# Front of an attention and conv encoder: query weights by heads, key weights side by side, one load queue in order, 11 warm products

## The edit

Load order and queue: the four early loads of ScalarE go to SyncE, so that all loads but the last store's stand on one queue, in the order of use. The early key weights of heads 0 and 1 are packed side by side, so that one instruction rounds both and one subtracts. The value weights come and are split in four pieces of two slabs instead of two of four. The query weights of heads 0 to 5 come head by head, each as soon as the squares in its slab have been added; before, they came in two groups of four and two. The own tokens for the queries are scaled from the slabs on chip (`gain_own`), in between the squares; the copy `XO`, which the residual needs, is loaded later. Head 1's keys are copied to `Kb[1]` and crossed into `acc_all`, without waiting for head 0's rotation, and are rotated before the first query group. The warm products are 11 instead of 14.

```diff
-X_SPLIT = 2
-WK_FIRST = X_SPLIT * P
...
+WK_FIRST, WK_SECOND, WK_MID = P, 2 * P, 4 * P
+WV_PIECE = 2
+
+L_WK = KT
+L_X = L_WK + 2 * WK_FIRST
...
+L_MORE = (N_LEAD, N_LEAD + 2 * P, N_LEAD + 6 * P)
...
-PE_WARM = 14
+PE_WARM = 11
...
+        Wk_both = at("Wk_both", [P, 2, 2, D], o_wk, F32R)
+        Wkr_both = at("Wkr_both", [P, 2, 2, D], o_wk)
+        Wkh, Wkl = ([Wk_both[:, s, part, :] for s in range(2)] for part in range(2))
+        Wkr = [Wkr_both[:, s, 1, :] for s in range(2)]
...
-        lead_wk = [lead[:, c:c + WK_FIRST] for c in (L_WK, 0)]
+        more = at("more", [P, L_MORE[2] - L_MORE[0]], o_v + 16 * K)
+        early_wk = (lead[:, L_WK:L_X], more[:, 0:2 * P], more[:, 2 * P:6 * P])
...
+                sp.dma_start(Xr[:, kt, :], x_in[kt]).then_inc(x_landed[kt][0], 16)
 
             def swap_k(h):
                 sp.wait_ge(k_copied, h + 1)
+                if h == 1:
+                    sp.wait_ge(sums_done, 1)
+                whole, crossed = (Kb[1], acc_all) if h == 1 else (rot[0], rot[1])
                 for q in range(4):
                     o, i = slice(32 * q, 32 * q + 32), slice(32 * (q ^ 1), 32 * (q ^ 1) + 32)
-                    sp.dma_start(rot[1][o, :], rot[0][i, :]).then_inc(k_swapped, 16)
+                    sp.dma_start(crossed[o, :], whole[i, :]).then_inc(k1_swapped if h == 1 else k_swapped, 16)
...
-                for i in range(2):
-                    kts = slice(4 * i, 4 * i + 4)
+                for i in range(KT // WV_PIECE):
+                    kts = slice(WV_PIECE * i, WV_PIECE * (i + 1))
                     sp.dma_start(Wvr[:, kts, :], wv_in[b, :, kts, :]).then_inc(wv_landed[i], 16)
 
-            sp.dma_start(lead[:, L_GAIN:L_X + HALF], lead_in[:, L_GAIN:L_X + HALF]).then_inc(lead_landed, 16)
-            sp.dma_start(lead[:, 0:L_GAIN], lead_in[:, 0:L_GAIN]).then_inc(wk_first_landed, 16)
-            sp.dma_start(Xr[:, 1, HALF:S], x_in[1, :, HALF:S]).then_inc(x_landed[1][1], 16)
+            sp.dma_start(lead[:, 0:L_X + HALF], lead_in[:, 0:L_X + HALF]).then_inc(lead_landed, 16)
+            sp.dma_start(lead[:, L_X + HALF:N_LEAD], lead_in[:, L_X + HALF:N_LEAD]).then_inc(x_landed[0][1], 16)
+            sp.dma_start(more[:, 0:2 * P], lead_in[:, L_MORE[0]:L_MORE[1]]).then_inc(wk_second_landed, 16)
+            load_x(1)
+            sp.dma_start(more[:, 2 * P:6 * P], lead_in[:, L_MORE[1]:L_MORE[2]]).then_inc(wk_mid_landed, 16)
             load_x(2)
             load_x(3)
             for h in range(2):
                 load_wk_late(h)
             for kt in range(4, KT):
                 load_x(kt)
-            sp.dma_start(par[:, 0:C_FFN], params_in[:, 0:C_FFN]).then_inc(gains_in, 16)
             load_wv(0)
             sp.dma_start(con[:, :], consts_in).then_inc(con_in, 16)
             sp.dma_start(pos_land[:, :], positions.partition_broadcast(P)).then_inc(pos_in, 16)
-            sp.dma_start(XO[:, :, :], x_in[:, :, 0:W].rearrange("k p n -> p k n")).then_inc(xo_in, 16)
+            sp.wait_ge(early_lo, 3)
+            sp.dma_start(V[:, 0:4, HALF:D], wq_in[:, Q_IN_X:HEADS, :].rearrange("p h (a n) -> p (h a) n", n=HALF)
+                         ).then_inc(wq_landed[Q_IN_X], 16)
+            for h in range(Q_IN_X):
+                sp.wait_ge(sq_added, h + 2)
+                sp.dma_start(Xr[:, 2 + h, :], wq_in[:, h, :]).then_inc(wq_landed[h], 16)
             sp.dma_start(lams[:, 0:4 * HD], lams_in.partition_broadcast(P)).then_inc(lam_in, 16)
-            sp.dma_start(V[:, 0:4, HALF:D], wq_in[:, Q_IN_X:HEADS, :].rearrange("p h (a n) -> p (h a) n", n=HALF)
-                         ).then_inc(wq_landed[2], 16)
-            sp.dma_start(par[:, C_FFN:N_PARAM], params_in[:, C_FFN:N_PARAM]).then_inc(par_in, 16)
             swap_k(0)
-            for i, (h0, h1) in enumerate(Q_GROUPS[0:2]):
-                sp.wait_ge(sq_added, (5, 7)[i])
-                sp.dma_start(Xr[:, 2 + h0:2 + h1, :], wq_in[:, h0:h1, :]).then_inc(wq_landed[i], 16)
...
                 if h == 1:
+                    swap_k(1)
+                    sp.dma_start(par[:, :], params_in).then_inc(par_in, 16)
                     swap_q(0)
-                    swap_k(1)
...
+                if h == 2:
+                    sp.dma_start(XO[:, :, :], x_in[:, :, 0:W].rearrange("k p n -> p k n")).then_inc(xo_in, 16)
...
             def first_k(h, kt):
 
-                if kt == 0:
-                    pe.wait_ge(wk_first_hi, h + 1)
-                elif kt == X_SPLIT:
-                    pe.wait_ge(wk_mid_hi, h + 1)
-                    pe.wait_ge(wk_mid_lo, h + 1)
-                elif kt == WK_MID // P:
-                    pe.wait_ge(wk_hi, h + 1)
-                    pe.wait_ge(wk_lo_early, h + 1)
+                if kt in EARLY_AT:
+                    i = EARLY_AT.index(kt)
+                    pe.wait_ge(early_hi if i < 2 else later_hi, i % 2 + 1)
+                    if kt:
+                        pe.wait_ge(early_lo, EARLY_AT.index(kt) + 1)
...
-                    if t == 0 and kt % 4 == 0:
-                        pe.wait_ge(wv_hi, 2 * b + kt // 4 + 1)
-                        pe.wait_ge(wv_lo[kt // 4], b + 1)
+                    if t == 0 and kt % WV_PIECE == 0:
+                        pe.wait_ge(wv_hi, (KT * b + kt) // WV_PIECE + 1)
+                        pe.wait_ge(wv_lo[kt // WV_PIECE], b + 1)
...
-                for i, (h0, _) in enumerate(Q_GROUPS):
-                    if h == h0:
-                        pe.wait_ge(wq_landed[i], 16)
+                pe.wait_ge(wq_landed[min(h, Q_IN_X)], 16)
...
             def square(kt):
                 act.wait_ge(x_lo, 2 * kt + 2)
+                act.wait_ge(xgo_made, kt + 1)
                 act.activation(Xr[:, kt, :], raw_x(kt, slice(0, S)), ACT.Square).then_inc(sq_made, 1)
...
                 act.wait_ge(k_proj, h + 1)
-                wait(act, k_made, h)
-                act.activation(rot[0][:, :], src, ACT.Copy).then_inc(k_copied, 1)
-
-            act.dma_start(lead[:, L_X + HALF:N_LEAD], lead_in[:, L_X + HALF:N_LEAD]).then_inc(x_landed[0][1], 16)
-            act.dma_start(Xr[:, 1, 0:HALF], x_in[1, :, 0:HALF]).then_inc(x_landed[1][0], 16)
-            for h in range(2):
-                act.dma_start(Wkr[h][:, WK_FIRST:WK_MID], wk_in[h, :, WK_FIRST:WK_MID]).then_inc(wk_mid_landed[h], 16)
+                if h > 1:
+                    act.wait_ge(k_made, h)
+                act.activation(Kb[1][:, :] if h == 1 else rot[0][:, :], src, ACT.Copy).then_inc(k_copied, 1)
+
...
-            def round_wk(c, landed, made):
-                for h in range(2):
-                    act.wait_ge(landed[h], 16)
-                    act.activation(Wkh[h][:, c], Wkr[h][:, c], ACT.Copy).then_inc(made, 1)
+            def gain_own(kt):
+                act.activation(YQ[:, kt, :], raw_x(kt, slice(0, W)), ACT.Copy, scale=gcol_first(kt)).then_inc(xgo_made, 1)
 
             round_x(0)
             round_x(1)
-            round_wk(slice(WK_FIRST, WK_MID), wk_mid_landed, wk_mid_hi)
+            act.wait_ge(wk_mid_landed, 16)
+            act.activation(Wk_both[:, :, 0, WK_SECOND:WK_MID], early_wk[2].rearrange("p (h n) -> p h n", h=2), ACT.Copy
+                           ).then_inc(later_hi, 1)
             round_x(2)
             round_x(3)
-            round_wk(slice(WK_MID, D), wk_landed, wk_hi)
-            for kt in range(4, KT - 1):
+            for h in range(2):
+                act.wait_ge(wk_landed[h], 16)
+            act.activation(Wk_both[:, :, 0, WK_MID:D], Wkr_both[:, :, 1, WK_MID:D], ACT.Copy).then_inc(later_hi, 1)
+            for kt in range(4, KT):
                 round_x(kt)
+                gain_own(kt - 4)
                 square(kt - 4)
-            round_x(KT - 1)
-            square(3)
-            round_wv(0, 0)
-            square(4)
-            round_wv(0, 1)
-            for kt in range(5, KT):
+            for i in range(KT // WV_PIECE):
+                round_wv(0, i)
+            for kt in range(4, KT):
+                gain_own(kt)
                 square(kt)
-            act.wait_ge(gains_in, 16)
-            act.wait_ge(xo_in, 16)
-            for kt in range(KT):
-                act.activation(YQ[:, kt, :], XO[:, kt, :], ACT.Copy, scale=gcol(0, kt)).then_inc(xgo_made, 1)
-
             swap_k(0)
+            swap_k(1)
             act.wait_ge(sums_done, 1)
             act.activation(R_all, PS[:, 6 * HALF:8 * HALF], ACT.Ln, bias=epsb[:, 0:1], scale=1.0 / D
                            ).then_inc(ln_done, 1)
@@ -934,9 +928,10 @@
                                ACT.Copy).then_inc(q_copied, 1)
 
             act.preload_act_table_set("trig_and_small")
+            act.wait_ge(tab, 9)
+            act.activation(cos_r[:, :], cos_r[:, :], ACT.Sin).then_inc(sin_done, 1)
             act.wait_ge(tab, 10)
             act.activation(sin_r[:, :], sin_r[:, :], ACT.Sin).then_inc(sin_done, 1)
-            act.activation(cos_r[:, :], cos_r[:, :], ACT.Sin).then_inc(sin_done, 1)
```

(167 more changed lines are left out.)

## What the kernel has to compute

```python
def rms_norm(x, g):
    y = x * rsqrt(mean(x * x, axis=-1) + 1e-5)
    return y * g

# x is 1 x 1024 x 1024; layer 0:
h = rms_norm(x, attn_norm_g)
q, k, v = split(h @ w_qkv, 3)                # 8 heads, two 64-wide halves each
q, k = rotary(q) * 64 ** -0.5, rotary(k)
p = softmax(q @ k.T)                         # per half-head, over all 1024 tokens
o = (p[0] - lam * p[1]) @ v                  # lam from four 64-vectors
x = x + (rms_norm(o, subln_g) * 0.8) @ w_o
x = x + conv_ffn(rms_norm(x, ffn_norm_g[0]))
# layer 1: x = x + short_conv(...), x = x + conv_ffn(...); out = rms_norm(x, final_norm_g)
```

## Where the time went without the edit

| what | value |
|---|---|
| time, median of 3 | 568.2 us |
| time of the profiled execution | 554.79 us |
| its span on the slowest core | 553.0 us |
| TensorE busy | 541.9 us (98%) |
| VectorE / ScalarE busy | 336.4 / 210.8 us |
| chain that ended last: TensorE / DMA | 89% / 7% |
| idle before the first query product | 3.57 us |
| granted TensorE clock, 48 to 52 / 52 to 56 / 56 to 60 / 60 to 70 us | 1.00 / 0.75 / 0.82 / 1.00 |
| rate of DMA, 16 to 28 us | 310 to 349 GB/s |

### Its profile

How to read it: one execution, slowest core, us unless ns; L and a number is a source line. 1 busy time by engine, 2 the same in 40 slices (tenths; PEclk the granted TensorE clock), 3 DMA queues, 4 the chain that set the end, 5 groups by cost and what they waited for, 6 DMA issues and landing times.

```text
span 553.0 us, 9536 instructions; the slowest of 8 cores (546.3 to 553.0 us)
## 1 busy us (share of the span) xinstructions
PE 541.9 (98%) x3906; PEld 499.6 (90%) x3906; DVE 336.4 (61%) x679; ACT 210.8 (38%) x361; POOL 20.6 (4%) x52
## 2 busy tenths in 40 slices
PE   9997999999999999999999999999999999999996
PEld 7785988888898888899999999999999999999884
DVE  3888576999989999642555554000333165588871
ACT  3975322434432324233533332002001254466661
POOL 0000000000000000004000000111000300000000
PEclk9999999999999999999999999999999999999999
DMA  8978410221520131089999999999999999744670
GB/s 203 325 195 252 123 49 13 64 77 42 187 78 1 38 92 63 0 260 328 345 337 341 339 338 322 354 335 342 322 341 334 300 292 293 224 138 144 208 239 38
DMA packets 21435, 114.98 MB, mean 208 GB/s; under 512 B 2832, under 2 KB 5008, under 8 KB 12176
## 3 DMA queue, kind: packets, MB, share of 16 engines
q1 hardware_dynamic: 20672, 113.33, 63.7%
q10 hardware_dynamic: 720, 1.05, 0.8%
HBM read 109.10 MB, written 0.52 MB: 198 GB/s over the span
## 4 chain that ended last, share of the span: by engine, by line
PE 89%; DMA 7%; SPq 2%; ACT 1%; issue 0%; DVE 0%; ACTq 0%; DVEq 0%
PE PS L729 37%; PE PS L546 13%; PE PS L482 12%; PE PS L708 10%; DMA XO<-x 5%; PE PS L642 3%; PE PS L574 3%; PE PS L597 3%; PE PS L665 3%; DMA Xr<-wq 2%; PE PS L768 2%; PE PS L767 2%; PE PS L766 2%; SPq L387 1%; ACT YQ L884 0%; SPq L393 0%
## 5 line engine op out<-in xcount | busy, mean ns | idle before, releaser
L729 PE MATMUL PS<-XG,ring 128*128 128x134 f32 (+2 forms) x1792 | 203.6, 275 | 0.0
L729 PEld LDWEIGHTS PS<-XG,ring 128*128 128x128 f32 x1792 | 203.1, 190 | 0.0
L1006 ACT ACTIVATE T<-raw,par 128x132 f32<-128x132 f32 (+1 forms) x88 | 42.9, 494 | 53.4 <-DVE raw L1306 52.5
L1306 DVE TENSOR_TENSOR raw<-PS,Rm 128x134 f32<-128x134 f32 (+1 forms) x88 | 25.4, 294 | 59.5 <-PE PS L729 44.9
L1318 DVE SCALAR_TENSOR_TENSOR T<-raw,par,T 128x132 f32<-128x132 f32 (+1 forms) x176 | 54.0, 350 | 5.4 <-ACT T L1006 1.6
L708 PE MATMUL PS<-H,ring 128*128 128x132 f32 (+1 forms) x480 | 54.2, 276 | 0.0
L708 PEld LDWEIGHTS PS<-H,ring 128*128 128x128 f32 x480 | 54.0, 190 | 0.0
L546 PE MATMUL PS<-Wvh,XGh 128*128 128x512 f32 x128 | 51.4, 401 | 0.0
L546 PE MATMUL PS<-Wvh,XGl 128*128 128x512 f32 x128 | 49.9, 390 | 0.0
L546 PE MATMUL PS<-Wvl,XGh 128*128 128x512 f32 x128 | 49.9, 390 | 0.0
L482 PE MATMUL PS<-XGh,Wkh 128*128 128x512 f32 x128 | 42.9, 396 | 0.9 <-ACT XGh L857 0.9
(11 more groups left out here) (135 smaller groups left out, 678.2 us busy)
## 6 DMA issues: line engine op xcount, KB each, us to landing
ring<-up SPq DMA_DIRECT2D x44, 1024.0 KB, 23.1
ring<-cin SPq DMA_DIRECT2D x8, 1536.0 KB, 36.3
ring<-down SPq DMA_DIRECT2D x8, 1408.0 KB, 27.7
ring<-rows SPq DMA_DIRECT2D x22, 512.0 KB, 4.2
Wvr<-wv SPq DMA_DIRECT2D x4, 1024.0 KB, 13.2
rot<-rot SPq DMA_DIRECT2D x32, 128.0 KB, 2.3
Xr<-x SPq DMA_DIRECT2D x6, 512.0 KB, 13.3
Wkr<-wk SPq DMA_DIRECT2D x6, 512.0 KB, 3.5
```

Of the source, the lines that this page charges most:

```text
L729: ins = pe.matmul(bank(b)[:, 0:W - 2 * s], ring[u % SLOTS][:, c:c + P], XG[:, kt, own(s)], start=kt == 0, stop=kt == KT - 1)
L1006: act.activation(T[p % 2][kind][:, 0:n - 2], raw[p % 2][kind][:, 1:n - 1], ACT.Identity, bias=ffn_col(l, p, kind, 3), scale=ffn_col(l, p, ...
L1306: dve.tensor_tensor(raw[p % 2][kind][:, 0:n], bank(2 + 2 * (p % 3) + kind)[:, 0:n], Rm[:, own(s)], ALU.mult).then_inc(raw_made, 1)
```

## A guess before measuring

The prediction took TensorE as the bound, fed at the front by a chain of loads and not idle later. Query wait 3.6, slow records 1.3 and value start 1.4 sum to 6.3 us, giving 561.9 us, range 559.0 to 565.0.

## On the chip

The kernel now needs 0.54% less time.

The changed kernel took 0.9946 of the time before, 95% interval 0.9929 to 0.9963: 550.15 to 550.65 us against 553.06 to 553.63, about 3.0 us. That is half of the 6.3 us forecast, and about the smallest gain in its range (568.2 - 565.0 = 3.2 us). On a second chip the ratio was 0.9972 (0.9959 to 0.9985).

A forecast was written before the change was run, and what follows sets the result against it.

The forecast's parts named there:

- The query wait is removed: At the front, TensorE's first query product no longer waits for the first four heads' query weights: 3.57 us.
- All 3.6 us of wait and 1.3 us of slow matmuls behind it come off the time: Query products: the 3.6 us wait goes, and the first 96 records, slow after the idle time, give back 1.3 us.
- The own tokens' load was the reason that the query weights came late: Query weights stood behind head 0's key swap, which waited for ScalarE, which waited 24.97 us for the own tokens.
- The value stage starts 1.4 us earlier: Value start: quarter pieces save 2.1 us, less four own-token scalings moved ahead on ScalarE, plus its 0.52 us wait; about 1.4.
- The shift lasts to the end: Later stages show no idle TensorE, so the whole 6.3 us shift should last to the end.
- Slower by late head loads: VectorE's adds end near 42 us, head loads land singly, TensorE waits at several heads: 571 us; chance of slower 0.03.

## Review

### Why the prediction was right in its direction and wrong in its size

The main cause of the gain: the loads of the first six heads' query weights stood in SyncE's program behind the swap of head 0's keys, and TensorE waited for them on some cores. With that swap moved behind these loads in the kernel before, and nothing else changed, it took 0.9928 of the time before on one chip and 0.9967 on another, where the whole change took 0.9972. With the change kept and the old query loading put back, it took 1.0025.

- **The query wait is removed** (counted 3.6 us): right, on core 7, the slowest of the profiled execution before, from which it was read. All cores of the changed kernel start the queries 0.61 us after the transposes.
- **All 3.6 us of wait and 1.3 us of slow matmuls behind it come off the time:** this step failed. The terms were sized well for core 7, which lost 3.57 us and 12.85 - 11.27 = 1.58 us. But the time is that of the slowest of eight cores, and the others had waits of 0 to 1.84 us and no slow matmuls behind them. Core 6, without any query wait, ended at 549.4 us against 553.0 of core 7, because its keys were late (its values start at 33.42 us, those of core 7 at 31.59). So at most 553.0 - 549.4 = 3.6 us could be had from these two terms together in that execution, not 3.57 + 1.58 = 5.2. Which core is hit differs by execution and chip: in 21 executions of the kernel before on one chip 45% of the cores passed 550 us, in 17 on another 15%.
- **The own tokens' load was the reason that the query weights came late:** right in part on core 7, wrong for the others. The chain showed 24.97 us of transfer, but ScalarE was busy with rounding and squares for nearly all of it and waited 2.08 us for the tokens on core 7. The cores that also waited for query weights (1, 2 and 4) waited 0.31 us or less for the tokens; cores 5 and 6 waited 1.16 and 1.40 us for the tokens and not at all for query weights. Moving the swap alone leaves the tokens' load in place and removes the query wait everywhere. So what counted was the place in the queue: on core 7 the weights were issued at 42.74 us, after the swap, and at 39.36 with the order turned, while VectorE's adds, which free their slabs, began at 34.12 us in both.
- **The value stage starts 1.4 us earlier:** this term was mis-sized. The mean start over the cores is 31.87 us before and 31.16 after, 0.7 us, and in the time of the slowest core nothing of it could be measured. The keys ended 1.2 us earlier (mean of the last key product 31.50 us before, 30.30 after), but the value weights were not ready earlier. From the rounding of input slab 4 to the first value product it took 13.08 us before on core 3, where nothing else held it, and 13.17 on the same core after. From the start of the value rounding to that product it took 4.37 us before and 2.45 after, so the smaller pieces save 1.9 us. But the four scalings, counted as half of the 2.49 us that eight take in a row, cost 0.5 us each in their place between other instructions (a round of rounding and squares takes 2.69 instead of 2.17 us), 2.0 us together. The 0.52 us wait of ScalarE for the value weights, which the sum took off this cost, stood on core 7 alone; on the others it was 0 to 0.27 us. The rounding of slab 4, which starts this chain, comes no earlier for the strict order on one queue: it begins at 17.97 us on average before and 17.99 after. The Trainium skill, page "DMA: Bandwidth & Descriptors", section "Issuing engines are not separate DMA queues", says that issuing from several engines saves only sequencer time, as all loads share the same engines; the trace agrees for this slab.
- **The shift lasts to the end:** right. From the scores of head 0 to the end it is 477.0 us before and 476.9 after.
- **Slower by late head loads:** did not happen. VectorE's adds do end as late as before (42.08 us on core 1 after, 41.99 on core 7 before), but the six loads go out one by one from about 29 us on, as the slabs come free, and no core waits for a head.

The sum, as measured: half of the forecast, 3.0 us (2.0 us on the second chip), and the query wait accounts for all of it that can be measured. The key and value part moves the value start of the mean core by 0.7 us in one pair of executions, but on the second chip the whole change and the moved swap alone end alike: 547.32 and 547.47 us for the mean core, 548.82 and 548.78 for the slowest.

### What to carry to other kernels

The cost of a wait, read on the slowest core of one execution, is an upper bound of what its removal can give there. Ask the same row on all cores, and price the removal by where the slowest of the other cores would end without it. A long transfer in the chain of waits is not yet a cost: look at what the engine that waits for it did meanwhile. And before a queue is rewritten, try the one line that stands in the wrong place.

### What the runs showed of the hardware

The wait for the same load differs between the cores of one execution, from 0 to 3.57 us in the kernel before and from 0 to 4.56 us in the changed kernel with its old query loading, and the share of late cores differs between chips (45% and 15% over 550 us). A removed wait makes the span steadier too: its standard deviation over cores fell from 2.35 us to 0.78 when the swap alone was moved.

Waiting cost a second time through the clock. Idle for 4.56 us, TensorE was granted 0.50 and then 0.71 of full speed, and the first 96 query records took 13.04 us; on cores that waited up to 1.84 us they took 11.24 to 11.27. The loss did not grow evenly with the wait: in that kernel waits of 2.84, 3.55, 3.71 and 4.26 us were followed by 12.81, 12.69, 13.62 and 12.72 us for the same records. The Trainium skill, page "TensorE: Matmul & The Clock Gate", section "Part 1: The HAM clock gate", describes a half-rate and a full-rate level that follow recent activity; 0.50 here agrees.

SyncE's issue of the small `lams` load (128 KB) stood for 15.63 us on core 7 of the kernel before (12.69 to 28.3 us), and 14.46 to 16.90 us on others; what held it was not tried.
